# First block's mixer: convolution taps, channel norm and pointwise product moved to the end, early gates in halves

**Trace summary.** The page is one execution under the profiler, slowest core; times in us unless marked ns, Lnnn a source line. Parts: engine busy times, 40 slices in busy tenths (PEclk is TensorE's granted clock), DMA queues, the critical chain, the costliest instruction groups (busy, mean ns, idle before and its releaser), DMA issues.

```text
span 2762.1 us, 39492 instructions
## 1 busy us (share of the span) xinstructions
PE 2694.9 (98%) x16138; PEld 2295.4 (83%) x16138; DVE 1662.9 (60%) x2432; ACT 1113.7 (40%) x1711; POOL 177.9 (6%) x137
## 2 busy tenths in 40 slices
PE   8999999999999999999999999999999999999998
PEld 5788889987788889887878988888897788888997
DVE  4668467756585677745546556555664645375654
ACT  3445356644453466422223433322332222245443
POOL 0060000000610000100000000000000000100000
PEclk9999999999999999999999999999999999999999
DMA  8652467756523677455454212443435434231553
GB/s 324 214 168 84 144 194 247 232 174 210 189 77 129 200 238 242 146 198 183 160 183 159 95 66 102 143 155 130 139 128 207 182 139 143 84 107 54 168 183 115
DMA packets 121892, 444.35 MB, mean 161 GB/s; under 512 B 13424, under 2 KB 14832, under 8 KB 121328
## 3 DMA queue, kind: packets, MB, share of 16 engines
q1 hardware_dynamic: 121712, 441.83, 47.0%
HBM read 440.73 MB, written 1.05 MB: 160 GB/s over the span
## 4 chain that ended last, share of the span: by engine, by line
PE 90%; DVE 5%; ACT 3%; DMA 2%; issue 1%; SPq 0%; DVEq 0%; ACTq 0%
PE ps L641 23%; PE ps L643 22%; PE ps L642 22%; PE ps L645 16%; PE ps L638 4%; PE ps L639 2%; DMA ring<-stream 2%; DVE rests L1898 1%; DVE area L2311 1%; ACT heads L1389 1%; DVE rs L1959 0%; DVE rt L2006 0%; DVE h_split L2015 0%; DVE rt L2160 0%; ACT L1512 0%
## 5 line engine op out<-in xcount | busy, mean ns | idle before, releaser
L641 PE MATMUL ps<-h_split,heads 128*128 128x256 f32 (+1 forms) x3192 | 1036.2, 325 | 12.6 <-DVE rests L1898 8.9
L642 PE MATMUL ps<-h_split,heads 128*128 128x256 f32 (+1 forms) x3192 | 1018.4, 319 | 0.0
L643 PE MATMUL ps<-h_split,rests 128*128 128x256 f32 (+1 forms) x3192 | 1018.3, 319 | 0.0
L1898 DVE TENSOR_TENSOR rests<-ring,heads 128x1024 fp32r<-128x1024 f32 x548 | 681.4, 1260 | 214.9 <-ACT heads L1389 207.8
L1389 ACT ACTIVATE heads<-ring 128x1024 fp32r<-128x1024 f32 x548 | 564.9, 1055 | 516.9 <-PE ps L643 221.2
L641 PEld LDWEIGHTS ps<-h_split,heads 128*128 128x128 f32 x3192 | 613.7, 192 | 103.4 <-ACT rt L1552 14.3
L642 PEld LDWEIGHTS ps<-h_split,heads 128*128 128x128 f32 x3192 | 614.0, 192 | 41.7 <-issue 1.9
L643 PEld LDWEIGHTS ps<-h_split,rests 128*128 128x128 f32 x3192 | 613.4, 192 | 41.3
L641 PE MATMUL ps<-hid_split,heads 128*128 128x512 f32 (+1 forms) x660 | 236.6, 358 | 0.0
L643 PE MATMUL ps<-hid_split,rests 128*128 128x512 f32 (+1 forms) x660 | 235.8, 357 | 0.0
L642 PE MATMUL ps<-hid_split,heads 128*128 128x512 f32 (+1 forms) x660 | 235.7, 357 | 0.0
(11 more groups left out here) (219 smaller groups left out, 2803.4 us busy)
## 6 DMA issues: line engine op xcount, KB each, us to landing
ring<-stream SPq DMA_DIRECT2D x830, 512.0 KB, 3.7
consts<-constants SPq DMA_DIRECT2D x1, 1728.0 KB, 11.3
x_sb<-x_in SPq DMA_DIRECT2D x1, 1024.0 KB, 11.6
x_sb<-ctx_in SPq DMA_DIRECT2D x1, 1024.0 KB, 5.5
out<-area SPq DMA_DIRECT2D x1, 1024.0 KB, 4.8
consts<-constants SPq DMA_DIRECT2D x1, 704.0 KB, 9.7
cols<-columns SPq DMA_DIRECT2D x1, 538.5 KB, 9.7
cols<-columns SPq DMA_DIRECT2D x1, 157.5 KB, 2.3
```

Of the source, the lines that this page charges most:

```text
L641: nc.tensor.matmul(out, lhsT[0], rhs[0], start=first, stop=False)
L642: nc.tensor.matmul(out, lhsT[0], rhs[1], start=False, stop=False)
L643: ins = nc.tensor.matmul(out, lhsT[1], rhs[0], start=False, stop=last)
L1898: nc.vector.tensor_tensor(rests[:, u % RING, :], ring[:, u % RING, :], as_f32(heads[:, n % HEADS_RING, :]), ALU.subtract)\
```

**Starting point.**

- time, median of 3 (lowest to highest): 2761.32 us (2760.61 to 2763.99)
- profiled execution, span: 2762.1 us
- TensorE (PE) busy: 2694.9 us, 98%
- VectorE (DVE) busy: 1662.9 us, 60%
- ScalarE (ACT) busy: 1113.7 us, 40%
- GpSimd (POOL) busy: 177.9 us, 6%
- chain that ended last: PE 90%, DVE 5%, ACT 3%, DMA 2%, issue 1%
- attention of layer 0, 192 to 289 us: PE busy 84.48 us, granted clock 0.95
- attention of layer 1, 753 to 850 us: PE busy 84.21 us, granted clock 0.95

**Computes.**

```python
z = h @ w_in                      # latents, q/k/v, conv_in, gate_logits
o_a = mla(...) @ w_mla_o          # 8 heads, causal softmax over 256 keys
o_b = moba(...) @ w_moba_o        # 8 heads
glu_a, glu_g = jnp.split(conv_in, 2, axis=-1)
u = glu_a * jax.nn.sigmoid(glu_g)                       # 256 x 512
u = causal_depthwise_conv(u, conv_dw_w, conv_dw_b)      # 31 taps
u = jax.nn.silu(layer_norm(u, conv_ln_g, conv_ln_b))
o_c = u @ w_conv_pw2 + b_conv_pw2
g = jax.nn.sigmoid(gate_logits.reshape(B, S, 3, D_MODEL))
merged = g[:, :, 0] * o_a + g[:, :, 1] * o_b + g[:, :, 2] * o_c
return merged @ w_out
```

**Patch.** The 23 taps of VectorE are cut into 46 halves (two of the four channel tiles each): 14 ahead of the attention, each two of them with the split of a weight unit ahead; 18 inside; 14 behind the attention's first five output tiles. The gates of the attention come in halves, behind two tasks of three, from the first task on; the first three third gates come behind its last three steps. Mean and variance come behind six output tiles, and the pointwise products last, each in a bank of its own. The third gates' sigmoids are kept in `third`. The diff, cut to its core:

```diff
             guests(l, "gate", m)
-        for m in range(2):
-            linear(f"gate2_{l}", KD, (m,))
-            linear(f"oa_{l}", 4, (m,))
-            linear(f"ob_{l}", 4, (m,))
-        linear(f"pw2_{l}", CC, range(2))
-        for m in range(2, KD):
-            linear(f"gate2_{l}", KD, (m,))
-            linear(f"pw2_{l}", CC, (m,))
-            linear(f"oa_{l}", 4, (m,))
-            linear(f"ob_{l}", 4, (m,))
+        for kind, m in BRANCH_ORDER:
+            if kind == "gate":
+                linear(f"gate2_{l}", KD, (m,))
+            elif kind == "attended":
+                linear(f"oa_{l}", 4, (m,))
+                linear(f"ob_{l}", 4, (m,))
+            elif kind == "convolved":
+                linear(f"pw2_{l}", CC, (m,))
         pair(f"out_{l}", late(range(KD)), 0)
         linear(f"out_{l}", KD, range(2, KD))
         ffn(f"up_{l}", f"down_{l}", SEQ)
...
 
 EARLY_MAT = "ones"
+
+
+BRANCH_ORDER = [("gate", 0), ("gate", 1), ("gate", 2), ("attended", 0), ("attended", 1), ("attended", 2)] + \
+    [(kind, m) for m in (3, 4, 5) for kind in ("gate", "attended")] + \
+    [("mean", 0), ("gate", 6), ("variance", 0), ("attended", 6), ("gate", 7)] + \
+    [("convolved", m) for m in range(3)] + [("attended", 7)] + [("convolved", m) for m in range(3, KD)]
+IN_ATTENTION = {15: 0, 16: 1, 17: 2}
+HALF_TAPS = 2 * (TAPS - POOL_TAPS)
+TAPS_BEFORE = 14
+TAPS_BEHIND = {0: 3, 1: 3, 2: 3, 3: 3, 4: 2}
+TAPS_WITHIN = HALF_TAPS - TAPS_BEFORE - sum(TAPS_BEHIND.values())
...
+        third = work[:, 0:KD * SEQ].rearrange("p (m t) -> p m t", m=KD)
...
-                    if t < tasks:
-                        between(t)
+                    between(t)
...
 
-                def early_gates(m):
-                    out = take_bank((p, "g01", m))
-                    linear(out[:, 0:SEQ], f"gate0_{l}", KD, m, hx)
-                    linear(out[:, SEQ:TOK], f"gate1_{l}", KD, m, hx, (p, "g01", m))
-                    guests_behind("gate", m)
+                open_gate = [None]
+
+                def early_gate(m, e):
+                    if e == 0:
+                        open_gate[0] = take_bank((p, "g01", m))
+                        linear(open_gate[0][:, 0:SEQ], f"gate0_{l}", KD, m, hx)
+                    else:
+                        linear(open_gate[0][:, SEQ:TOK], f"gate1_{l}", KD, m, hx, (p, "g01", m))
+                        guests_behind("gate", m)
+
+                def third_gate(m):
+                    linear(take_bank((p, "g2", m))[:, 0:SEQ], f"gate2_{l}", KD, m, hx, (p, "g2", m))
 
                 for q in last_cols:
...
                                 True, True, (p, "qms") if b and c == 3 else None)
                 for m in range(3):
-                    early_gates(m)
...
 
-                attention((p, "at"), 16, scores, values, heads_ready,
-                          lambda t: early_gates(3 + t // 3) if t % 3 == 2 else None)
-
-                outs = {}
-
-                def third_gate(m):
-                    outs[m] = take_bank((p, "g2c", m))
-                    linear(outs[m][:, 0:SEQ], f"gate2_{l}", KD, m, hx, (p, "g2", m))
+                def filled(t):
+                    if t % 3 < 2 and 3 + t // 3 < KD:
+                        early_gate(3 + t // 3, t % 3)
+                    if t in IN_ATTENTION:
+                        third_gate(IN_ATTENTION[t])
+
+                attention((p, "at"), 16, scores, values, heads_ready, filled)
 
                 def convolved(m):
                     if m == 0:
                         pe.wait_ge(scalar_done, A.at((p, "oc")))
-                    linear(outs[m][:, SEQ:TOK], f"pw2_{l}", CC, m, lambda k: oc[:, k, :], (p, "g2c", m))
+                    linear(take_bank((p, "c", m))[:, 0:SEQ], f"pw2_{l}", CC, m, lambda k: oc[:, k, :], (p, "c", m))
 
                 def attended(m):
                     out = take_bank((p, "oab", m))
@@ -1125,28 +1141,27 @@
                         pe.wait_ge(scalar_done, A.at(("read", ((p, "at"), "o", 7))))
                     linear(out[:, 0:SEQ], f"oa_{l}", 4, m, lambda k: attn[:, k, :])
                     linear(out[:, SEQ:TOK], f"ob_{l}", 4, m, lambda k: attn[:, 4 + k, :], (p, "oab", m))
-
-                out = take_bank((p, "lnm"))
-                pe.wait_ge(vector_done, V.at((p, "dwc")))
-                for k in range(CC):
-                    product(out[:, 0:SEQ], mat("ones"), dwc[:, k, :], k == 0, k == CC - 1,
-                            (p, "lnm") if k == CC - 1 else None)
-                third_gate(0)
-                out = take_bank((p, "lnv"))
-                pe.wait_ge(scalar_done, A.at((p, "csq")))
-                for k in range(CC):
-                    product(out[:, 0:SEQ], mat("ones"), csq[:, k, :], k == 0, k == CC - 1,
-                            (p, "lnv") if k == CC - 1 else None)
-                attended(0)
-                hook()
-                third_gate(1)
-                attended(1)
-                convolved(0)
-                convolved(1)
-                for m in range(2, KD):
-                    third_gate(m)
-                    convolved(m)
-                    attended(m)
+                    if m == 0:
+                        hook()
+
+                def channel_mean(_):
+                    out = take_bank((p, "lnm"))
+                    pe.wait_ge(vector_done, V.at((p, "dwc")))
+                    for k in range(CC):
+                        product(out[:, 0:SEQ], mat("ones"), dwc[:, k, :], k == 0, k == CC - 1,
+                                (p, "lnm") if k == CC - 1 else None)
+
+                def channel_variance(_):
...
@@ -1719,38 +1734,40 @@
                     return lambda b: rs[:, 16 + HEADS * b + t - HEADS:17 + HEADS * b + t - HEADS]
 
                 def gates_behind(t):
-                    if t % 3 == 2:
+                    if t % 3 == 1 and 3 + t // 3 < KD:
                         early_gates(3 + t // 3)
                     if t == 2:
                         mod_rows(*guests[2])
 
                 attention((p, "at"), 16, 2, per_query,
                           lambda c: attn[:, c, :], gates_behind)
+                def third_gates(m):
+                    act.wait_ge(tensor_done, after(T, (p, "g2", m)))
+                    nc.scalar.activation(third[:, m, :], bank((p, "g2", m))[:, 0:SEQ], ACT.Sigmoid)\
+                      .then_inc(scalar_done, A.mark(("read", (p, "g2", m))))
+
+                def merged_heads(m):
+                    act.wait_ge(vector_done, after(V, (p, "merged", m)))
+                    nc.scalar.activation(hr[:, 0, m, SEQ:TOK], merged[:, m, :], ACT.Copy)\
+                      .then_inc(scalar_done, A.mark((p, "mergedh", m)))
+
+                for m in range(6):
+                    third_gates(m)
                 act.wait_ge(vector_done, after(V, (p, "cen")))
                 nc.scalar.activation(csq[:, :, :], dwc[:, :, :], ACT.Square).then_inc(scalar_done, A.mark((p, "csq")))
+                third_gates(6)
                 act.wait_ge(tensor_done, after(T, (p, "lnv")))
                 nc.scalar.activation(rs[:, 0:SEQ], bank((p, "lnv"))[:, 0:SEQ], ACT.Sqrt, bias=col("eps"),
                                      scale=1.0 / CONV_CH)\
                   .then_inc(scalar_done, A.mark(("read", (p, "lnv"))))
+                third_gates(7)
                 act.wait_ge(vector_done, after(V, (p, "lnn")))
                 for c in range(CC):
                     nc.scalar.activation(oc[:, c, :], dwc[:, c, :], ACT.Silu, bias=col(f"ln_b_{l}", c),
                                          scale=col(f"ln_g_{l}", c))\
                       .then_inc(scalar_done, A.mark((p, "oc") if c == CC - 1 else None))
-                def merged_heads(m):
-                    act.wait_ge(vector_done, after(V, (p, "merged", m)))
-                    nc.scalar.activation(hr[:, 0, m, SEQ:TOK], merged[:, m, :], ACT.Copy)\
-                      .then_inc(scalar_done, A.mark((p, "mergedh", m)))
-
                 for m in range(KD):
-                    if m >= 2:
-                        act.wait_ge(vector_done, after(V, (p, "merged", m - 2)))
-                    act.wait_ge(tensor_done, after(T, (p, "g2c", m)))
-                    nc.scalar.activation(sg2[:, m % 2, :], bank((p, "g2c", m))[:, 0:SEQ], ACT.Sigmoid)\
-                      .then_inc(scalar_done, A.mark((p, "sg2", m)))
-                    if m >= 1:
-                        merged_heads(m - 1)
-                merged_heads(KD - 1)
+                    merged_heads(m)
                 norm((*p, "ffn"), SEQ, 1, lambda k: x_step(p, "out", k), lambda k, v: mods_sb[:, l, 3 * KD + k:3 * KD + k + 1])
                 ffn1((*p, "ffn"), l)
...
                     hook(*guest)
-                dve.wait_ge(scalar_done, after(A, ("read", (p, "qms"))))
-                step(nc.vector.reciprocal(rs[:, 0:16], rs[:, 0:16]))
-                for at, sign in ((16, 1.0), (32, -1.0)):
```

(130 more changed lines are left out.)

**Outcome.** The kernel now needs 0.52% more time.

The changed kernel took 2775.38 us (median of 4, 2772.34 to 2778.62), the kernel before, on the same chip, 2760.97 us (2760.54 to 2763.99): a ratio of 1.0052, 95% interval 1.004 to 1.0065. The forecast was 2743 us.

A forecast was written before the change was run, and what follows sets the result against it. TensorE was taken to bound the kernel nearly everywhere, so gains come from its idle time: 16 us a layer to be had, less 2 staying and 5 for a new wait, 9 a layer, 18 in both: 2743 us, range 2729 to 2757.

The forecast's parts named there:

- where the time lay: First block's mixer, attention: 12.5 us of TensorE idle time in 97 us, largest part 6.04 us awaiting VectorE's shares; layer 2 alike.
- about 2 us of the 16 to stay: Attention, each layer: of about 16 us that can be had, idle time and slowed matmuls, about 2 us remain.
- the new wait: Ahead of the first pointwise product: last third gate's sigmoid, table load, SiLUs; 4 to 5 us, with clock some 5 a layer.
- the clock: Attention: granted clock averages 0.95, 9.7 us at 1.2 GHz, most spent idle; slowed matmuls estimated at 3 us a layer.
- The rival that was named: Ahead of the attention: GpSimd's taps slow VectorE, weight splits come late, TensorE idles in gates; 2770 us; slower 0.05.
- The sum: Both layers' mixers: 16 - 2 - 5 = 9 us a layer gained, 18 us in both, giving 2743 us.

**Why the prediction was wrong.**

**The main cause.** The change made the kernel 14.4 us slower (2760.97 to 2775.38) because the early gates are dealt in halves: a gate's bank is taken one attention task before it is full, while ScalarE reads it only after the copies behind the next transposition and a table load of 1.28 us. TensorE comes round to the same bank before that, and stands four times a layer for 1.69 to 2.38 us. With the gates dealt whole again, and all else of the change kept, the kernel took 2756.59 us; with the halves kept and only ScalarE's sigmoid moved ahead of its copies, 2756.29 us. Either way about 19 us come back, more than the whole loss, and the halves put alone into the kernel before make it slower, 2769.81 us. The forecast was 2743 us, 32 us too low; these 19 us are the largest part of that.

**Right: where the time lay.** The forecast put TensorE's idle time in the mixer, 12.5 us a layer, down to VectorE in the main, and had it removed by moving 28 of 46 half taps out of the attention and by half pairs of gate work between the tasks. Over the whole run the waits for VectorE's shares fell from 24.2 to 4.5 us, to 13.8 by the half pairs alone; a single wait of 1.56 us a layer for split weights appeared ahead of the attention.

**Wrong: "about 2 us of the 16 to stay".** The forecast counted 16 us a layer as lost, 12.5 us of idle time and 3 us of slowed matmuls, and let 2 us of them stay. This term took for granted that a filler (gate work put between two tasks) only hides a wait. It left out what the filler holds, a bank, and who frees it. Of the idle time in the attention and up to its end, 3.4 us a layer stood for VectorE, 8.1 us for early gates' sigmoids and 2.2 us, at the attention's end, for the first third gate's sigmoid, whose bank TensorE also needed back: 13.7 us instead of 2. This is the step that failed.

**Right: the new wait.** The forecast put 4 to 5 us, and 5 with the clock, on the first pointwise product, which waits for a sigmoid, a table load and four SiLUs. It measured 3.86 us of idle time, a little under that, and moving the last third gate's sigmoid behind the SiLUs brought 10.6 us for both layers, 5.3 each.

**Right in size, wrong in sign for this kernel: the clock.** The 3 us a layer of slowed matmuls were counted as won. They were not: layer 0's attention kept a mean granted clock of 0.95, though no wait in it is over 2.4 us. With the gates dealt whole it was 1.00. The size was about right: up to the mixer's output layer 0 took 227.7 us in the kernel before and 217.1 us in the changed kernel with both sigmoids moved, 10.6 us for 6.9 us of idle time less, so 3.7 us beside it. One reading under the estimate was wrong: most of the time at 1.2 GHz was said to be spent idle. In layer 0 of the kernel before the lower clock held from 198.5 to about 205.3 us and from about 283.8 to 287.2 us, 10.2 us in all, and TensorE stood idle for 1.8 us of it, up to 200.31. Windows of the kernel before (span, its length, busy us of PE, PEld, DVE, ACT and POOL, granted clock, DMA share, GB/s):

```profile
198.50:200.30 1.80, 0.00 (x0) 0.02 (x1) 1.80 (x3) 0.00 (x0) 1.70 (x2) 0.50 0.00 0
200.30:205.30 5.00, 4.99 (x23) 5.00 (x24) 4.86 (x12) 2.35 (x6) 4.92 (x5) 0.50 0.00 0
284.00:287.00 3.00, 3.00 (x18) 2.59 (x16) 0.00 (x0) 0.49 (x1) 0.00 (x0) 0.50 0.03 5
```

**The rival that was named.** The forecast's strongest way to a slower kernel, 2770 us, was that VectorE's taps run slowed beside GpSimd's ahead of the attention, and that the gates then wait for split weights. The kernel did come out slower, but not by this: it cost one wait of 1.56 us a layer.

**The sum.** With both sigmoids moved in ScalarE's order (the early gates' ahead of its copies, the last third gate's behind the SiLUs) and all else of the change kept, the kernel took 2741.02 us. That it is near the 2743 us forecast is luck: the forecast kept the new wait, 5 us a layer. Without it the same sum gives 2733 us, so its other terms were 8 us too hopeful, 4 a layer: 5.6 us of idle time a layer stay even in this kernel, not 2.

The order of ScalarE's queue is what turns a free sigmoid into a late one: in one such case it stood idle for 4.16 us, 2.6 of them beside a full gate, behind a copy whose input did not exist yet. The Trainium skill, "PSUM — Partial Sum Buffer", section "Engine vs sequencer instructions", says that the queues of ScalarE and VectorE are strict FIFO; this trace agrees for ScalarE, with those 4.16 us. The Trainium skill, "Perfetto Trace Analysis", section "Optimization Strategy", says that a gap that keeps repeating on the engine that should be busy can mean that the next tile finds no buffer; here the gap that repeated every third task, at 1.69 and 2.38 us, was just that.

**What to carry to other kernels.**

When work is cut into pieces that share one accumulation bank, the bank is held from the first piece to the reader of the last: count the tenants until it comes round, and put its reader in its queue ahead of everything that waits for work which the producer issues later. Relieving one engine shows its worth only after the next releaser in line is looked at: list for each filler which bank it takes and which instruction frees it. A change that loses can hide a gain, as here, where two moves of a sigmoid in ScalarE's order made 14 us slower into 20 us faster.

**What the runs showed of the hardware.**

Short waits cost clock too. In the changed kernel no wait inside the attention is over 2.4 us, and still parts of it were granted 1.2 instead of 2.4 GHz. The waits of 1.69 us (up to 220.35) and 2.38 us (up to 239.21) end in or just ahead of windows of 10 us with a lower mean clock; the last two windows, of 2 us, lie wholly at the lower level (columns: span, its length, busy us of PE, PEld, DVE, ACT and POOL, granted clock, DMA share, GB/s):

```profile
220.00:230.00 10.00, 9.65 (x62) 8.91 (x63) 4.39 (x13) 5.46 (x14) 0.00 (x0) 0.83 0.12 37
230.00:240.00 10.00, 7.62 (x52) 6.18 (x50) 5.43 (x16) 5.49 (x11) 0.00 (x0) 1.00 0.20 70
240.00:250.00 10.00, 10.00 (x59) 8.25 (x58) 4.26 (x13) 4.20 (x12) 0.00 (x0) 0.83 0.16 55
222.00:224.00 2.00, 2.00 (x11) 1.77 (x10) 1.59 (x7) 0.94 (x4) 0.00 (x0) 0.50 0.00 0
242.00:244.00 2.00, 2.00 (x9) 1.67 (x9) 1.45 (x6) 1.94 (x6) 0.00 (x0) 0.50 0.01 4
```

The length of a wait does not settle it. With only the early gates' sigmoids moved ahead of ScalarE's copies, a wait of 1.84 us that ended at 206.41 was followed by the lower clock; with the last third gate's sigmoid moved as well, which changes nothing up to there, the same wait, ended at 206.42, was not. The window from 208 to 210 us in the two:

```profile
208.00:210.00 2.00, 2.00 (x10) 1.71 (x9) 1.93 (x4) 1.54 (x6) 1.90 (x2) 0.50 0.00 0
208.00:210.00 2.00, 2.00 (x18) 1.94 (x17) 1.93 (x4) 1.53 (x6) 1.90 (x2) 1.00 0.00 0
```

What the waits cost in all is read between two marks, a small matmul ahead of the attention and the first update of the residual behind the mixer. Layer 0 took 235.3 us between them in the changed kernel and 217.1 us with both sigmoids moved (134.27 to 351.4): 18.2 us for 12.0 us of idle time removed; layer 1 gave 16.9 us (233.9 to 217.1, from 684.04 to 901.1) for as much. That is 1.4 to 1.5 us for each microsecond of waiting. With only the early gates' sigmoids moved it was 18.8 us in both layers for 16.3 us of idle time, 1.2 us for each: there the lower clock followed other waits, such as the one above.

A switch of ScalarE's function table cost 1.28 us in the changed kernel: the copy ahead of it ended at 237.24, the load started at 237.26 and the sigmoid behind it at 238.56, 1.30 us later. The Trainium skill, "ScalarE: Activation LUTs", section "What ACT_TABLE_LOAD costs", adds a drain and comes to about 2.66 us for each switch; the load's length agrees with this trace, the drain does not show in it, and the measurement decides.
